# Half units in the last super block of the MoE gate and up products, and full transposes of the activations in pairs

### Which function is being tuned?

```python
def swiglu(h, w_gu, w_down):
    g, u = jnp.split(h @ w_gu, 2, axis=-1)
    return (jax.nn.silu(g) * u) @ w_down

def moe_swiglu(h, w_router, b_router, w_gu, w_down):
    logits = h.astype(F32) @ w_router.astype(F32) + b_router.astype(F32)
    top_v, top_i = lax.top_k(logits, TOP_K)
    top_w = jax.nn.softmax(top_v, axis=-1)
    combine = jnp.sum(jax.nn.one_hot(top_i, N_EXPERTS, dtype=F32) * top_w[..., None], axis=-2)
    y = jnp.zeros(h.shape, F32)
    for e in range(N_EXPERTS):
        y = y + combine[..., e:e + 1] * swiglu(h, w_gu[e], w_down[e]).astype(F32)
    return y.astype(h.dtype)
```

### Which lines change?

The last super block has one full round (chunk 20 for three groups, chunk 21 for group 0) and one round of four half units (chunk 21 for groups 1 and 2, each in two halves of 64 gate and 64 up columns), in place of two full rounds. Silu and the product with up of that round are instructions of their own on ScalarE and VectorE. The 16 full blocks of an expert are turned with one full 128 x 128 transpose each in place of four matmuls; the round of half units keeps four matmuls, with the matching half of the identity's columns. Super blocks 0 and 1 are turned together after the products of super block 2, super blocks 2 and 3 after those of 4, and 4 and 5 at f == 10 of the down product.

```diff
--- before.py
+++ after.py
@@ -200,10 +200,16 @@
 
 def moe_rounds(sb):
 
-    units = [(4 * sb + u // SG, u % SG) for u in range(12 if sb < SUPERS - 1 else 6)]
-    while len(units) % 4:
-        units.append(units[len(units) - 6])
-    return [units[i:i + 4] for i in range(0, len(units), 4)]
+    units = [(4 * sb + u // SG, u % SG, 0) for u in range(12 if sb < SUPERS - 1 else 4)]
+    rounds = [units[i:i + 4] for i in range(0, len(units), 4)]
+    if sb == SUPERS - 1:
+        rounds.append([(FC - 1, g, part) for g in (1, 2) for part in range(2)])
+    return rounds
+
+
+def moe_width(sb, r):
+
+    return P // 2 if sb == SUPERS - 1 and r == 1 else P
 
 
 def moe_banks(sb):
@@ -1169,20 +1175,21 @@
                         k = per * kp + kk
                         for r, units in enumerate(rounds):
                             o = 256 * (r % 2)
-                            for j, (f, g) in enumerate(units):
-                                out = ps[banks[r // 2]][32 * j:32 * j + 32, o:o + 256]
+                            w = moe_width(sb, r)
+                            for j, (f, g, part) in enumerate(units):
+                                out = ps[banks[r // 2]][32 * j:32 * j + 32, o:o + 2 * w]
                                 x = xe[:, k, 32 * g:32 * g + 32]
-                                c0 = (WIDE if not last else 256) * kk + P * (f - 4 * sb)
+                                c0 = (WIDE if not last else 256) * kk + P * (f - 4 * sb) + w * part
                                 first = k == 0 and r % 2 == 0
                                 if s[1] == s[0] + 1:
-                                    mm = pe.matmul(out, x, ring[:, s[0]:s[0] + 2, c0:c0 + P], start=first,
+                                    mm = pe.matmul(out, x, ring[:, s[0]:s[0] + 2, c0:c0 + w], start=first,
                                                    stop=(k == KD - 1), skip_group_check=True)
                                     if r == 0 and j == 0 and kk == 0:
                                         pay_all(mm)
                                 else:
                                     for u in range(2):
-                                        mm = pe.matmul(ps[banks[r // 2]][32 * j:32 * j + 32, o + P * u:o + P * u + P],
-                                                       x, ring[:, s[u], c0:c0 + P], start=(first and u == 0),
+                                        mm = pe.matmul(ps[banks[r // 2]][32 * j:32 * j + 32, o + w * u:o + w * u + w],
+                                                       x, ring[:, s[u], c0:c0 + w], start=(first and u == 0),
                                                        stop=(k == KD - 1), skip_group_check=True)
                                         if r == 0 and j == 0 and kk == 0:
                                             pay_all(mm)
@@ -1197,16 +1204,19 @@
 
             def transposed(sb):
 
-                rounds = moe_rounds(sb)
                 pe.wait_ge(S["mgu_act"], G.at("mgu_act", acts[sb]))
                 bank = 4 + sb % 2
                 pe.wait_ge(*G.emptied(bank))
-                for r in range(len(rounds)):
+                for r in range(len(moe_rounds(sb))):
+                    if moe_width(sb, r) == P:
+                        mm = pe.transpose(ps[bank][:, P * r:P * r + P], mact[:, 3 * sb + r, :], ident)
+                        if r == 0:
+                            pay_all(mm)
+                        continue
                     for j in range(4):
-                        mm = pe.matmul(ps[bank][32 * j:32 * j + 32, P * r:P * r + P],
-                                       mact[:, 3 * sb + r, 32 * j:32 * j + 32], ident, start=True, stop=True)
-                        if r == 0 and j == 0:
-                            pay_all(mm)
+                        part = ident.rearrange("p (g h c) -> p g h c", g=2, h=2)[:, :, j // 2, :]
+                        mm = pe.matmul(ps[bank][32 * j:32 * j + 32, P * r:P * r + 64],
+                                       mact[:, 3 * sb + r, 32 * (j % 2):32 * (j % 2) + 32], part, start=True, stop=True)
                 mm.then_inc(S["aT_psum"], 1)
                 turned[sb] = G.filled(bank, "aT_sb")
 
@@ -1217,7 +1227,8 @@
                 for sb in range(SUPERS):
                     gate_up(sb, before_it if sb == 0 else None)
                     acts[sb] = G.seen("mgu_act")
-                    if sb >= 1:
+                    if sb in (2, 4):
+                        transposed(sb - 2)
                         transposed(sb - 1)
                 if after is not None:
                     gather(after)
@@ -1226,6 +1237,7 @@
                 for f in range(FC):
                     s = block_in()
                     if f == 10:
+                        transposed(SUPERS - 2)
                         transposed(SUPERS - 1)
                     if f % 4 == 0:
                         pe.wait_ge(S["aT_sb"], G.at("aT_sb", turned[f // 4]))
@@ -1593,26 +1605,30 @@
             def expert(tables, gathers):
 
                 def copy_T(sb):
-                    n = len(moe_rounds(sb))
+                    n = sum(moe_width(sb, r) for r in range(len(moe_rounds(sb))))
                     sc.wait_ge(S["aT_psum"], G.next("aT_psum"))
-                    sc.copy(mactT[:, 384 * sb:384 * sb + P * n], ps[4 + sb % 2][:, 0:P * n]).then_inc(
+                    sc.copy(mactT[:, 384 * sb:384 * sb + n], ps[4 + sb % 2][:, 0:n]).then_inc(
                         S["aT_sb"], G.up("aT_sb"))
 
                 if tables:
                     scatter_tables()
                 for sb in range(SUPERS):
-                    n = len(moe_rounds(sb))
+                    n = SG if sb < SUPERS - 1 else 1
                     c0 = 512 * moe_banks(sb)[0]
                     gate = psum[:, c0:c0 + 256 * n].rearrange("p (r u c) -> p r u c", r=n, u=2)[:, :, 0, :]
                     sc.wait_ge(S["mgu_psum"], G.next("mgu_psum"))
                     if G.turn is not None or G.seen("mgu_act") > 1:
                         sc.wait_ge(S["mgu_act"], G.at("mgu_act", G.seen("mgu_act") - 1))
                     G.n["mgu_act"] = G.seen("mgu_act") + 1
+                    if sb == SUPERS - 1:
+                        act_(me[:, sb % 2, 1, 0:64], psum[:, c0 + 256:c0 + 320], ACT.Silu)
                     act_(me[:, sb % 2, 0:n, :], gate, ACT.Silu).then_inc(S["mgu_silu"], G.up("mgu_silu"))
-                    if sb >= 1:
+                    if sb in (2, 4):
+                        copy_T(sb - 2)
                         copy_T(sb - 1)
                 if gathers:
                     gathered()
+                copy_T(SUPERS - 2)
                 copy_T(SUPERS - 1)
                 sc.wait_ge(S["y2_psum"], G.next("y2_psum"))
                 sc.copy(y2.rearrange("p a b -> p (a b)"), psum[:, 3072:3840]).then_inc(S["y2"], G.up("y2"))
@@ -2152,12 +2168,14 @@
                 if not first:
                     scattered()
                 for sb in range(SUPERS):
-                    n = len(moe_rounds(sb))
+                    n = SG if sb < SUPERS - 1 else 1
                     c0 = 512 * moe_banks(sb)[0]
                     gu = psum[:, c0:c0 + 256 * n].rearrange("p (r u c) -> p r u c", r=n, u=2)
                     v.wait_ge(S["mgu_psum"], G.next("mgu_psum"))
                     v.wait_ge(S["mgu_silu"], G.next("mgu_silu"))
                     b = me[:, sb % 2, 0:n, :]
+                    if sb == SUPERS - 1:
+                        tt(mact[:, 3 * sb + 1, 0:64], me[:, sb % 2, 1, 0:64], psum[:, c0 + 320:c0 + 384], ALU.mult)
                     tt(mact[:, 3 * sb:3 * sb + n, :], b, gu[:, :, 1, :], ALU.mult).then_inc(
                         S["mgu_act"], G.up("mgu_act"))
```

### What does the profiler show before the change?

The page is one execution under the profiler, slowest core; times in us unless marked ns, Lnnn a source line. Parts: engine busy times, 40 slices in busy tenths (PEclk is TensorE's granted clock), DMA queues, the critical chain, the costliest instruction groups (busy, mean ns, idle before and its releaser), DMA issues.

```text
span 2216.6 us, 58037 instructions
## 1 busy us (share of the span) xinstructions
PE 2096.0 (95%) x26890; PEld 1462.8 (66%) x26890; DVE 455.6 (21%) x1059; ACT 367.9 (17%) x825; POOL 159.5 (7%) x234
## 2 busy tenths in 40 slices
PE   6999789899999999999988898899999999999997
PEld 2575458744444444445655697798888879988887
DVE  1056345611000000011544264200000100000000
ACT  3013443312000000001144232310000001000000
POOL 0002036210000000000011450000000000000000
PEclk8999789989999999998998899899999999999999
DMA  9222440072222222222233502299999999999995
GB/s 344 57 70 73 152 152 5 4 180 76 76 76 76 76 76 76 76 67 58 85 111 111 151 4 77 94 357 363 356 362 346 368 344 365 359 347 366 360 363 211
DMA packets 216215, 403.01 MB, mean 182 GB/s; under 512 B 12193, under 2 KB 82849, under 8 KB 215841
## 3 DMA queue, kind: packets, MB, share of 16 engines
q1 hardware_dynamic: 215968, 399.23, 52.1%
HBM read 398.13 MB, written 1.05 MB: 180 GB/s over the span
## 4 chain that ended last, share of the span: by engine, by line
PE 90%; ACT 3%; DMA 3%; DVE 2%; issue 2%; POOL 1%; SPq 0%; DVEq 0%; ACTq 0%; POOLq 0%
PE ps L1178 20%; PE ps L1041 14%; PE ps L1234 10%; PE ps L621 7%; PE ps L1060 7%; PE ps L617 4%; PE ps L1000 4%; PE ps L556 2%; DMA ring<-in_w_mod 2%; PE ps L1184 2%; PE ps L814 2%; PE ps L832 2%; PE ps L1206 1%; PE ps L825 1%; PE ps L572 1%
## 5 line engine op out<-in xcount | busy, mean ns | idle before, releaser
L1178 PE MATMUL ps<-ring,arena 128*32 128x256 f32 x7936 | 447.1, 379 | 2.1 <-issue 1.3
L1178 PEld LDWEIGHTS ps<-ring,arena 128*32 128x32 f32 x7936 | 369.9, 110 | 59.9 <-issue 7.1
L1041 PE MATMUL ps<-aT,ring 128*128 128x512 f32 x704 | 302.7, 593 | 3.4 <-ACT aT L1341 3.4
L1041 PEld LDWEIGHTS ps<-aT,ring 128*128 128x128 f32 x704 | 133.4, 190 | 172.6 <-issue 170.6
L1234 PE MATMUL ps<-ring,arena 128*32 128x256 f32 x4224 | 235.7, 379 | 1.5 <-issue 1.5
L1234 PEld LDWEIGHTS ps<-ring,arena 128*32 128x32 f32 x4224 | 191.9, 110 | 38.1 <-issue 3.6
L621 PE MATMUL ps<-aT,ring 128*128 128x512 f32 (+1 forms) x448 | 172.0, 543 | 5.9 <-ACT aT L1341 5.9
L1060 PE MATMUL ps<-arena,ring 128*128 128x512 f32 x352 | 151.3, 592 | 1.6 <-DVE arena L2059 1.6
L2040 DVE SCALAR_TENSOR_TENSOR hT<-ps,mcol,hT 128x256 f32<-128x256 f32 x104 | 43.6, 477 | 512.0 <-PE ps L1149 311.3
L621 PEld LDWEIGHTS ps<-aT,ring 128*128 128x128 f32 x448 | 85.7, 194 | 89.6 <-issue 81.7
L1060 PEld LDWEIGHTS ps<-arena,ring 128*128 128x128 f32 x352 | 66.8, 190 | 86.1 <-issue 83.7
(11 more groups left out here) (246 smaller groups left out, 2002.3 us busy)
## 6 DMA issues: line engine op xcount, KB each, us to landing
ring<-in_moe_gu SPq DMA_DIRECT2D x352, 512.0 KB, 6.3
ring<-in_moe_down SPq DMA_DIRECT2D x176, 512.0 KB, 6.0
ring<-in_w_mod SPq DMA_DIRECT2D x96, 512.0 KB, 7.0
ring<-in_w_in SPq DMA_DIRECT2D x44, 512.0 KB, 3.7
ring<-in_ffn_gu SPq DMA_DIRECT2D x44, 512.0 KB, 3.5
ring<-in_ffn_down SPq DMA_DIRECT2D x22, 512.0 KB, 3.2
ring<-in_w_out SPq DMA_DIRECT2D x8, 512.0 KB, 12.9
ring<-in_w_out SPq DMA_DIRECT2D x16, 256.0 KB, 11.4
```

The source lines that it names most:

```text
L1041: mm = pe.matmul(ps[banks[2 * u + x]][:, :], w[:, k4, P * x:P * x + P], aT[:, k, :], start=(k == 0), stop=(k == KD - 1))
L1178: mm = pe.matmul(out, x, ring[:, s[0]:s[0] + 2, c0:c0 + P], start=first, stop=(k == KD - 1), skip_group_check=True)
```

### How fast was the old version?

| | |
|---|---|
| time, median of 3 runs | 2219.39 us (2218.59 to 2220.38) |
| the profiled execution: its own time, and its span | 2218.41 us, 2216.6 us |
| TensorE matmul (PE) busy | 2096.0 us, 95% |
| TensorE weight load (PEld) busy | 1462.8 us, 66% |
| VectorE (DVE) busy | 455.6 us, 21% |
| ScalarE (ACT) busy | 367.9 us, 17% |
| L1178, gate and up matmuls | 447.1 us busy, x7936 |
| L1234, down matmuls | 235.7 us busy, x4224 |
| L1184, gate and up matmuls whose two buffers are not neighbours in the ring | 46.0 us busy, x1536 |
| L1206, turning of the activations | 45.6 us busy, x1088 |

### Faster or slower?

The kernel needs nearly the same time, 0.26% less.

The changed kernel took 2213.95 us (median of 19 runs, 2204.45 to 2219.61) against 2220.07 us for the kernel before on the same chip (19 runs): the ratio is 0.9974, with a 95% interval of 0.9962 to 0.9986. It is faster by 0.26%, about 6 us, less than half of the 14 us forecast and outside the range of 2200 to 2213 us.

What follows compares the result with a forecast made beforehand. The prediction took TensorE to set the pace in the expert stage, with weights in reserve. From 2219.4 us it took 13.3 us for the half units and 1 us for the turning: 2205 us, range 2200 to 2213.

Steps and rivals of the forecast that it cites:

- The last super block becomes 1.66 us shorter for each expert: Last super block, expert stage: 64 of 128 records become half as wide, saving 1.66 us per expert, 13.3 us for eight.
- The row of matmuls of 128 columns: Price for the half-wide records of the last super block: 2.88 us / 96 = 30.0 ns each, against 55.9 ns.
- The turning gains between nothing and 2 us in all: Transposing blocks in each expert: about 3.7 us becomes 3.3 us plus 0.2 us, gaining about 0.2 us per expert.
- The 206 ns for a full transpose: Price of each full 128 by 128 transpose in the turning: 16 took 3.29 us, so 3.3 us per expert.
- The change of array form: At the turning, going from column groups to the full array and back may cost something; three such places instead of six.
- TensorE time that is removed should show in the end: Expert stage: TensorE sets the pace and weights have reserve, so the removed TensorE time shortens the kernel, to 2205 us.
- TensorE's busy share: Expert stage: TensorE was busy 617.26 us of 620 us at the full granted clock, so it sets the pace.
- the reserve of the DMA engines: Expert stage: DMA moved 358 GB/s but 396 GB/s in a down product stretch, so weights have about a tenth in reserve.
- Full transposes don't overlap and cost 421 ns each, about 2231 us: Strongest rival, at the turning: transposes among products add 3.0 us per expert against 1.66 us saved; chance of slower 0.05.
- The DMA engines are full, so the gain turns into waits for the ring: Weaker rival, expert stage: DMA at share 0.98 is full, time stays near 2218 us; chance of same 0.08.

### Why was the prediction wrong?

The prediction said 2205 us, 14 us faster, and 2213.95 us was measured, 6 us faster than the kernel before (ratio 0.9974, 0.9962 to 0.9986).

**The main cause: TensorE's instructions.** The change saves about 20 us of TensorE work, and about 14 us of it come back because TensorE runs out of instructions at the gather that follows the last super block. In the profiled executions the expert stage went from 787.9 to 784.3 us with the full weight traffic, and from 779.3 to 759.8 us when only half of each weight buffer was loaded: 19.5 us saved, 3.6 kept, 15.9 given back. The waits named "issue", 14.4 us in place of 2.8 us, and the stretches at half clock behind three of them, another 5 us, make up about that.

That the instructions are what is missing rests on four measurements. The longest standstills move by a fixed distance in the code, 13 or 14 matmul records earlier with each expert, and four of the seven lie inside a gather that waits for no weights. Each ends some 2.4 us after a 16,384-byte packet of the instruction queue began, and so do all 38 standstills over 0.15 us in the eight kernels traced (2.19 to 2.60 us), while such packets begin over 6 us apart on average. With the gather done by 16 full matmuls in place of 64 in column groups (96 records of matmuls and 96 of loads fewer, at 1.1 us more TensorE time for each gather), the changed kernel became 11 us faster (ratio 0.9923 in place of 0.9974), while the same edit made the kernel before 10.9 us slower. And with half of the weight traffic one standstill of 0.8 us was left. Why a packet begins so late is open; with half the traffic the one at that standstill began about 1 us sooner. The Trainium skill, "Runtime: NRT & Kernel Launch", section "Instruction fetch mechanics", says that the sequencer refills its instruction memory in 16 KiB blocks of 256 instructions through a DMA queue of its own; the packet size in this trace agrees, and so do the 256 instructions that TensorE and its sequencer run from one packet to the next on average. The same section calls the fetch hidden behind the issue of instructions; here it wasn't, by up to 2.6 us at a time (2.96 us with the half units alone), and the measurement decides.

**"The last super block becomes 1.66 us shorter for each expert": right.** The busy time went from 7.16 us to 5.41 us. From its first record to the first one behind it, it takes 5.23 us with the change and 6.93 us with only the turning changed, 1.70 us less. The row of matmuls of 128 columns gave the price. What the row could not give is what the time is worth: with the half units alone the kernel took 2211.58 us, ratio 0.9989 (0.9966 to 1.0012), no clear gain for 14 us less work. The half units keep the number of instructions and take the time in which the next ones could arrive.

**"The turning gains between nothing and 2 us in all": mis-sized.** The kernels with half the traffic differ by 2.63 us for each expert, of which 1.70 us are the half units, so the turning is worth 0.93 us, 7 us in all. The 206 ns for a full transpose had been read from the routing, where the granted clock was 0.50 for all but the last three of them. Two windows of the kernel before, in those transposes and at the last three:

```profile
1396.00:1398.80 2.80, 2.80 (x14) 2.80 (x15) 2.24 (x15) 1.17 (x2) 0.00 (x0) 0.50 0.00 0
1398.86:1399.16 0.30, 0.30 (x5) 0.30 (x4) 0.17 (x2) 0.26 (x1) 0.00 (x0) 1.00 0.00 0
```

At 0.50 they start 0.21 us apart and take 421 ns each, at 1.00 they start 0.11 us apart and take 273 ns. Among the products, at full clock, six took 0.80 us, 133 ns each. The change of array form, priced at nothing to a little, is about 0.2 us where a batch begins (0.31 us from the last product's start to the first transpose's, where the small matmuls of the kernel before start 0.13 us behind it). Alone, the turning made the kernel 13.5 us faster (ratio 0.9939, 0.9918 to 0.9959). In its profiled execution the expert stage was 10.7 us shorter (777.2 us against 787.9 us). 7 us of that are the turning's work and 0.8 us fewer standstills (2.0 us of waits in place of 2.8 us). Some 3 us are spread over stretches without a standstill, and what gave them is not shown.

**"TensorE time that is removed should show in the end": the step that failed.** It rested on TensorE's busy share and on the reserve of the DMA engines. Both were read rightly: no wait of TensorE in the expert stage of either kernel ends on a weight transfer. But 617 us busy of 620 us only says that TensorE lost little at the old pace; it doesn't say that everything which feeds it could go faster. The small waits on "issue" in the kernel before, 1.5 us in all at the down product just behind the gather, were that limit, already touched: they too end 2.23 to 2.40 us after an instruction packet began. With half the weight traffic the kernel before became 8.6 us shorter in its expert stage (779.3 us), though only 2.8 us had shown as waits, so a busy share near 100% hid a loss of about 1%. What the other 5.8 us were is not shown.

**The rivals.** "Full transposes don't overlap and cost 421 ns each, about 2231 us" fell with the 133 ns measured; its 421 ns, too, belong to the half clock (and its own terms give 2230 us). "The DMA engines are full, so the gain turns into waits for the ring" had the right place and the wrong queue: gain did turn into waits, and the traffic took part in it, but what came too late were instructions, not weights.

The two parts of the change do not add up. Turning alone is 13.5 us faster, half units alone 2.4 us (not clear of zero), both together 6 us.

### What carries over to other kernels?

Where an unrolled kernel streams weights at the full rate, count the instructions of TensorE for each microsecond beside its busy time: a cut that keeps their number and shortens their time may give most of its gain back as waits in the densest stretches, and there fewer, larger matmuls can win though they cost more TensorE time. Small waits on "issue" in the kernel before, at places that shift by nearly equal steps from one repeat of the code to the next (here records 181, 184 and 186 behind three gathers), are the sign to look for; compare them with the packets of the instruction queue. Read the granted clock beside every duration that is carried over to another stretch. When a change has two parts, time each alone, as one may be hiding what the other loses.

### What did the runs show of the hardware?

- In 38 standstills of eight kernels TensorE went on 2.19 to 2.60 us after a 16,384-byte instruction packet had begun. It ran 256 instructions on average from one packet to the next.
- With half the weight traffic such a packet took about as long (median 1.01 us, against 1.07 us), but at the same place of the code it began 1.41 us instead of 0.36 us before TensorE stopped.
- A standstill of 2.1 to 2.3 us was followed, in three of seven experts, by 3.4 us at a granted clock of 0.50 (1.2 GHz), which cost 1.7 us more; one of 2.56 us was not.
- Full 128 x 128 fp32 transposes among dense products took 133 ns each. In a row they started 0.11 us apart at full clock and 0.21 us apart at a granted clock of 0.50. Entering the full array from column groups cost about 0.2 us.
- Sixteen gather matmuls with 128 x 128 stationary operands took 3.74 us, where 64 in four column groups took 2.64 us.
